# One matmul per sequence for the sample's scores and values, and stationary weights in the sample's down projection

## The diff under test

The queries are written into a tile with zeros in the other group's 64 partitions (QTZ), so that one matmul of 128 partitions scores both key groups of a sequence: 16 matmuls of 8 columns in place of 32 of 4. The values use all 128 columns, and the copy behind takes the half that belongs to each group. In the down projection the weights become stationary, 128x128 at a time, and the 16 samples move; the result is transposed, is summed over the two halves in SYT and is transposed back and added to the residual in a new task `sfin` in tile 2. One matmul with zeros closes each accumulation.

```diff
@@ timetable
     if t == RT + 1:
+        task(1, 2, "sfin")
         task(5, 5, "norm", "fs", 0, 0)
...
@@ ffn, TensorE
                 for q2, fl in enumerate(fls):
                     pe.wait_ge(*after("s_ffts", h, fl // 2))
-                    ins = e.matmul(ps[0:NSMP, :], FFTS[:, HF * h + fl, :], WF[:, p % NW, q2 * 512:(q2 + 1) * 512], start=(fl == 0), stop=(fl == HF - 1))
+                    for c in range(4):
+                        w = WF[:, p % NW, q2 * 512 + c * 128:q2 * 512 + (c + 1) * 128]
+                        ins = e.matmul(ps[:, c * NSMP:(c + 1) * NSMP], w, FFTS[:, HF * h + fl, :], start=(fl == 0 and c == 0), stop=False)
+                if pc == 5:
+
+                    ins = e.matmul(ps[:, 0:64], IDB[:, :], ZERO[:, :], start=False, stop=True)
                 if pc % 2:
                     ins.then_inc(*done("piece", p))
+
+        def sfin(k):
+            if k == 0:
+                pe.wait_ge(*after("s_add", 1, 1))
+                for dh in range(2):
+                    ps = take(("sy", dh), "s_y", dh)
+                    for c in range(4):
+                        ins = e.transpose(ps[0:NSMP, c * 128:(c + 1) * 128], SYT[:, dh, c, :], IDF[:, :])
+                    ins.then_inc(*done("s_yt", dh))
...
@@ smp, TensorE
-            if k in (6, 7, 8, 9):
-                half, g = divmod(k - 6, 2)
-                pe.wait_ge(*after("s_qts"))
+            if k in (6, 8):
+                half = (k - 6) // 2
+                pe.wait_ge(*after("s_qts", 1))
                 pe.wait_ge(*after(f"l_kct{half}", half))
-                ps = take(("s_sc", half, g), "s_sts", half, g)
-                r = slice(g * 64, (g + 1) * 64)
+                ps = take(("s_sc", half), "s_sts", half)
                 for b in range(8):
-                    ins = e.matmul(ps[:, 0:32].rearrange("p (c b) -> p c b", c=4)[:, :, b], KCT[half][r, b, :], QTS[r, :, 8 * half + b], start=True, stop=True)
-                ins.then_inc(*done("s_sc", half, g))
+                    ins = e.matmul(ps[:, 0:64].rearrange("p (c g b) -> p c g b", c=4, g=2)[:, :, :, b], KCT[half][:, b, :], QTZ[:, :, :, 8 * half + b], start=True, stop=True)
+                ins.then_inc(*done("s_sc", half))
...
-                ps = take(("s_pv",), "s_atts")
-                for g in range(2):
-                    r = slice(g * 64, (g + 1) * 64)
-                    o = ps[r, 0:64].rearrange("p (c b) -> p c b", c=4)
-                    for b in range(NSMP):
-                        e.matmul(o[:, :, b], VC[b // 8][:, b % 8, r], PTSS.rearrange("p (c g) b -> p c g b", g=2)[:, :, g, b], start=(b == 0), stop=False)
-                    ins = e.matmul(o, ZKV[:, 128 + g * 64:128 + (g + 1) * 64], PND[0:NSMP].rearrange("p (c g) b -> p c g b", g=2)[:, :, g, :], start=False, stop=True)
+                ps = take(("s_pv",), "s_atts", 1)
+                for b in range(NSMP):
+                    e.matmul(by_head(ps)[:, :, :, b], VC[b // 8][:, b % 8, :], PTSS.rearrange("p (c g) b -> p c g b", g=2)[:, :, :, b], start=(b == 0), stop=False)
+                ins = e.matmul(by_head(ps), ZKV[:, 128:256], PND[0:NSMP].rearrange("p (c g) b -> p c g b", g=2), start=False, stop=True)
                 ins.then_inc(*done("s_pv"))
...
@@ smp, ScalarE
-                e.copy(QTS, MB.of(("s_qt",))[:, 0:64].rearrange("p (c b) -> p c b", c=4)).then_inc(*done("s_qts"))
...
+                act.wait_ge(*after("s_qz"))
+                for g in range(2):
+                    r = slice(g * 64, (g + 1) * 64)
+                    e.copy(QTZ[r, :, g, :], MB.of(("s_qt",))[r, 0:64].rearrange("p (c b) -> p c b", c=4)).then_inc(*done("s_qts", g))
...
-                e.copy(ATTS, MB.of(("s_pv",))[:, 0:64].rearrange("p (c b) -> p c b", c=4)).then_inc(*done("s_atts"))
+                for g in range(2):
+                    r = slice(g * 64, (g + 1) * 64)
+                    e.copy(ATTS[r], by_head(MB.of(("s_pv",)))[r, :, g, :]).then_inc(*done("s_atts", g))
...
@@ adds, VectorE
-                x = XSMP[:, dh * 512:(dh + 1) * 512]
+                ps = MB.of(("sd", h, dh))[:, 0:64].rearrange("p (c b) -> p c b", c=4)
...
-                e.tensor_tensor(x, MB.of(("sd", h, dh))[0:NSMP, :], x, ALU.add).then_inc(*done("s_add", h, dh))
+                    e.tensor_tensor(SYT[:, dh], ps, SYT[:, dh], ALU.add).then_inc(*done("s_add", h, dh))
+                else:
+                    e.tensor_copy(SYT[:, dh], ps).then_inc(*done("s_add", h, dh))
+
+        def sfin(k):
+            for dh in range(2 if k == 1 else 0):
+                x = XSMP[:, dh * 512:(dh + 1) * 512]
+                dve.wait_ge(*after("s_yt", dh))
+                e.tensor_tensor(x, MB.of(("sy", dh))[0:NSMP, :], x, ALU.add).then_inc(*done("s_y", dh))
```

More of the change, by code:

```diff
@@ L26 @@
 SHARED = {
-    "pe_smp": ("s_front", "s_z", "s_bd", "s_qt", "s_sc", "s_st", "s_pt", "s_pv", "s_gram", "s_wo"),
+    "pe_smp": ("s_front", "s_z", "s_bd", "s_qt", "s_sc", "s_st", "s_pt", "s_pv", "s_gram", "s_wo", "s_yt"),
     "act_smp": ("s_xr", "s_gx", "s_zq", "s_zk", "s_qts", "s_sts", "s_s", "s_e", "s_en", "s_pts", "s_atts", "s_xcb", "s_th", "s_ea", "s_ea2", "s_be", "s_fth"),
-    "dve_smp": ("s_cv", "s_rb", "s_k1", "s_u1", "s_h0", "s_h", "s_u", "s_rec", "s_n", "s_sn", "s_d", "s_p", "s_pd", "s_res", "s_fy", "s_ffts", "s_add", "s_gr"),
-    "pool_smp": ("s_rv", "s_rs"),
+    "dve_smp": ("s_cv", "s_rb", "s_k1", "s_u1", "s_h0", "s_h", "s_u", "s_rec", "s_n", "s_sn", "s_d", "s_p", "s_pd", "s_res", "s_fy", "s_ffts", "s_add", "s_gr", "s_y"),
+    "pool_smp": ("s_qz", "s_rv", "s_rs"),
     "dve_prep": ("idb", "nsink", "der0", "der_c", "der", "bda_c", "bdx_c", "winc", "woutc"),
@@ L139 @@
 XSTG_SLOT = 10
+STAGE_AT = {}
 def timetable(t):
@@ L148, in task @@
     def task(start, stages, name, *args):
-        plan.append((start, stages, name, args))
+        plan.append((start, STAGE_AT.get((t, name), range(stages)), name, args))
     if t >= 1:
@@ L206, in timetable @@
     for j in range(NSLOT[t]):
-        side = [(name, j - start, *args) for start, stages, name, args in plan if 0 <= j - start < stages]
+        side = [(name, at.index(j - start), *args) for start, at, name, args in plan if j - start in at]
         ffn = [("ffn", j, t)] if 0 <= t < NT else []
@@ L264, in emit @@
     PW = sb("PW", [128, 2])
+    ZERO = sb("ZERO", [128, 64], BF16)
     RES = [sb(f"RES{i}", [128, 4, D]) for i in range(2)]
@@ L293, in emit @@
     STH = SZ[:, 176:208].rearrange("p (q b) -> p q b", q=2)
+    SYT = SZ[:, 208:336].rearrange("p (d c b) -> p d c b", d=2, c=4)
     by_batch = lambda ap: ap.rearrange("p (b k) -> p b k", b=8)
@@ L302, in emit @@
     PRD = XSTG[0:NSMP, 0:512].rearrange("p (c g d) -> p c g d", c=4, g=2)
+    QTZ = XSTG[:, 512:640].rearrange("p (c g b) -> p c g b", c=4, g=2)
     ZQ = SZ[0:NSMP, 0:512]
@@ L330, in emit, with by_head @@
     XNSLOT = norm_slots()
+    def by_head(bank):
+        return bank[:, 0:128].rearrange("p (c g b) -> p c g b", c=4, g=2)
     def bf(bank):
@@ L635, in smp @@
                 pe.wait_ge(*after("s_zq"))
-                ps = take(("s_qt",), "s_qts")
+                ps = take(("s_qt",), "s_qts", 1)
                 for c in range(4):
@@ L646, in smp @@
                 ins.then_inc(*done("s_bd"))
-            if k in (6, 7, 8, 9):
-                half, g = divmod(k - 6, 2)
-                pe.wait_ge(*after("s_qts"))
+            if k in (6, 8):
+                half = (k - 6) // 2
+                pe.wait_ge(*after("s_qts", 1))
                 pe.wait_ge(*after(f"l_kct{half}", half))
-                ps = take(("s_sc", half, g), "s_sts", half, g)
-                r = slice(g * 64, (g + 1) * 64)
+                ps = take(("s_sc", half), "s_sts", half)
                 for b in range(8):
-                    ins = e.matmul(ps[:, 0:32].rearrange("p (c b) -> p c b", c=4)[:, :, b], KCT[half][r, b, :], QTS[r, :, 8 * half + b], start=True, stop=True)
-                ins.then_inc(*done("s_sc", half, g))
+                    ins = e.matmul(ps[:, 0:64].rearrange("p (c g b) -> p c g b", c=4, g=2)[:, :, :, b], KCT[half][:, b, :], QTZ[:, :, :, 8 * half + b], start=True, stop=True)
+                ins.then_inc(*done("s_sc", half))
             if k in (11, 12):
                 n = k - 11
-                pe.wait_ge(*after("s_sts", 1, 1))
+                pe.wait_ge(*after("s_sts", 1))
                 ps = take(("s_st", n), "s_s", n)
@@ L673, in smp @@
                 pe.wait_ge(*after("l_vc1", 1))
-                ps = take(("s_pv",), "s_atts")
-                for g in range(2):
-                    r = slice(g * 64, (g + 1) * 64)
-                    o = ps[r, 0:64].rearrange("p (c b) -> p c b", c=4)
-                    for b in range(NSMP):
-                        e.matmul(o[:, :, b], VC[b // 8][:, b % 8, r], PTSS.rearrange("p (c g) b -> p c g b", g=2)[:, :, g, b], start=(b == 0), stop=False)
```

(30 more changed lines are left out.)

## The computation

```python
def _sample_attention(q, k, v, k_buf, v_buf, sinks):
    k_all = jnp.concatenate([k_buf.astype(k.dtype), k], axis=1)
    v_all = jnp.concatenate([v_buf.astype(v.dtype), v], axis=1)
    ...
    o = _sink_attention(q[:, None], k_all[:, None], v_all[:, None], mask, sinks)

def _layer(x, ...):
    xn = _rmsnorm(x, norm1_g)
    z = jnp.einsum('btd,de->bte', xn, w_in)
    ...
    h = x + jnp.einsum('bte,ed->btd', mix, w_out)
    hn = _rmsnorm(h, norm2_g)
    ff = jax.nn.silu(jnp.einsum('btd,df->btf', hn, w_gate)) * jnp.einsum('btd,df->btf', hn, w_up)
    y = h + jnp.einsum('btf,fd->btd', ff, w_down)
```

## Where the time went without the edit

| what | before |
|---|---|
| time, median of 3 runs (range) | 828.78 us (827.74 to 829.15) |
| profiled execution: time, span of its slowest core | 828.02 us, 826.5 us |
| spans of the 8 cores | 817.3 to 826.5 us |
| busy: TensorE, VectorE, ScalarE, GpSimd | 745.3, 455.9, 369.3, 192.6 us |
| 150 to 172 us (sample scores): TensorE busy, clock, DMA | 21.68 of 22 us, 1.00, 0.79 |
| 400 to 430 us (sample down, first half): the same | 29.04 of 30 us, 1.00, 0.60 |
| 500 to 530 us (sample down, second half): the same | 29.79 of 30 us, 1.00, 0.46 |

### Profiler output for the unedited kernel

The page is one execution under the profiler, slowest core; times in us unless marked ns, Lnnn a source line. Parts: engine busy times, 40 slices in busy tenths (PEclk is TensorE's granted clock), DMA queues, the critical chain, the costliest instruction groups (busy, mean ns, idle before and its releaser), DMA issues.

```text
span 826.5 us, 14805 instructions; the slowest of 8 cores (817.3 to 826.5 us)
## 1 busy us (share of the span) xinstructions
PE 745.3 (90%) x4584; PEld 366.8 (44%) x4668; DVE 455.9 (55%) x913; ACT 369.3 (45%) x666; POOL 192.6 (23%) x374
## 2 busy tenths in 40 slices
PE   1876399998989899999899999999889999999994
PEld 1433355555534454555345454444444444444441
DVE  3788752649347554476466563465756553633433
ACT  5487644483537452365546352356644432310102
POOL 2061711233145341223143131012031010100001
PEclk9986689999899999999999999999999999999997
DMA  8996222775878997399756674356733333845432
GB/s 243 310 233 151 62 92 40 129 155 86 199 127 168 169 210 154 76 260 241 166 128 156 170 199 109 122 201 199 161 111 121 115 107 121 258 141 165 153 115 102
DMA packets 61340, 128.61 MB, mean 156 GB/s; under 512 B 7648, under 2 KB 10880, under 8 KB 61104
## 3 DMA queue, kind: packets, MB, share of 16 engines
q1 hardware_dynamic: 46432, 101.84, 39.8%
q0 software_dynamic: 14832, 25.83, 21.1%
HBM read 127.48 MB, written 28.12 MB: 188 GB/s over the span
## 4 chain that ended last, share of the span: by engine, by line
PE 70%; issue 7%; DVE 7%; ACT 6%; DMA 5%; POOL 3%; SPq 1%; DVEq 0%; POOLq 0%; ACTq 0%
PE FB L572 29%; PE FB L601 15%; PE MB L432 7%; PE MB L541 5%; DMA wf_scr<-WF 3%; DMA RES<-w_in 2%; DVE XC L967 2%; PE MB L612 1%; ACT P L796 1%; PE MB L511 1%; PE MB L424 1%; PE FB L590 1%; PE MB L552 1%; PE MB L654 1%; DVE MB L999 1%
## 5 line engine op out<-in xcount | busy, mean ns | idle before, releaser
L572 PE MATMUL FB<-XT,WF 128*128 128x512 bf16 x1369 | 316.1, 379 | 3.3 <-issue 1.0
L572 PEld LDWEIGHTS FB<-XT,WF 128*128 128x128 bf16 x1408 | 133.8, 98 | 158.3 <-issue 6.3
L601 PE MATMUL FB<-WF,FFT 128*128 128x512 bf16 x640 | 152.5, 384 | 3.6 <-DVE RES L1062 2.1
L828 ACT ACTIVATE TH<-FB 128x512 f32<-128x512 f32 x88 | 52.6, 598 | 172.6 <-PE FB L572 171.8
L1053 DVE SCALAR_TENSOR_TENSOR TH<-TH,FB 128x512 f32<-128x512 f32 x88 | 60.3, 685 | 125.7 <-PE FB L572 124.8
L1255 POOL DMA_DIRECT2D WF<-w_ffn x102 | 58.2, 573 | 209.3 <-PE FB L572 58.5
L601 PEld LDWEIGHTS FB<-WF,FFT 128*128 128x128 bf16 x660 | 62.3, 99 | 77.6 <-issue 12.7
L1062 DVE TENSOR_TENSOR RES<-FB,RES 128x512 f32<-128x512 f32 x64 | 42.2, 690 | 65.7 <-PE FB L601 54.3
L432 PE MATMUL MB<-XT,WIN 128*128 128x512 bf16 x316 | 77.1, 385 | 0.8 <-issue 0.2
L1184 POOL TENSOR_SCALAR SM<-SM 128x1 f32<-128x1 f32 (+1 forms) x68 | 15.8, 232 | 234.6 <-ACT JUNK L721 222.3
L1055 DVE SCALAR_TENSOR_TENSOR FFT<-FB,TH 128x512 bf16<-128x512 f32 x88 | 60.9, 692 | 9.4
(11 more groups left out here) (242 smaller groups left out, 891.7 us busy)
## 6 DMA issues: line engine op xcount, KB each, us to landing
WF<-wf_scr SPq DMA_DIRECT2D x162, 256.0 KB, 2.9
WF<-w_ffn POOLq DMA_DIRECT2D x94, 256.0 KB, 6.3
wf_scr<-WF SPq DMA_DIRECT2D x64, 256.0 KB, 7.2
RES<-xp SPq DMA_DIRECT2D x16, 512.0 KB, 7.7
y_p<-RES SPq DMA_DIRECT2D x16, 512.0 KB, 4.8
RES<-w_in SPq DMA_DIRECT2D x14, 512.0 KB, 7.1
XSTG<-xp SPq DMA_DIRECT2D x9, 512.0 KB, 7.5
RES<-w_out SPq DMA_DIRECT2D x8, 512.0 KB, 5.8
```

What stands on the lines that cost most here:

```text
L572: ins = e.matmul(FB[ib][:, :], w, XT2[:, c, :], start=(c == 0), stop=(c == 7))
L601: ins = e.matmul(FB[s][:, :], FFT[:, fl * 512 + s * 128:fl * 512 + (s + 1) * 128], w, start=(fl == 0), stop=(fl == HF - 1))
L828: e.activation(TH[:, f % 2, :], FB[2 * fl % 4][:, :], AF.Tanh, scale=0.5).then_inc(*done("th", t, f))
```

## Expected

TensorE was taken to bound both stretches with sample work. Gains of 5, 3.9 and 2 us less 1.5 us added made 9.4 us; about four fifths, 7.5 us, gave 821.3 us, 8 in 10 between 816.5 and 826.

## Measured

The kernel now needs 0.74% less time.

| | before | after |
|---|---|---|
| time, median of 5 runs (range) | 828.78 us (827.74 to 829.53) | 822.73 us (819.61 to 827.41) |
| ratio, 95% interval | | 0.9926 (0.990 to 0.9951) |
| profiled execution: time, span of its slowest core | 828.02 us, 826.5 us | 819.61 us, 818.1 us |
| median span of the 8 cores | 822.45 us | 816.35 us |
| TensorE busy, slowest core | 745.3 us | 731.5 us |

The kernel became 6.05 us faster. The profiled execution after is the fastest of its five, so its 8.4 us against the execution before are more than the median gives.

What follows compares the result with a forecast made beforehand.

Steps and rivals of the forecast that it cites:

- The down projection: Sample's down projection: 44 wide matmuls, 13.5 us, become 176 small ones, 5.4 us plus 3.4 us of tails; gain near 5 us.
- a tail of 0.14 us: Down projection: about 0.14 us (169 less 30 ns) added after each of 24 pieces, 3.4 us in all.
- The scores: Sample's attention scores: 64 fp32 passes costing 7.8 us are halved at 0.12 us each, leaving 3.9 us; gain 3.9 us.
- the opening sentence: Both stretches with sample work: TensorE is busy nearly all the time, so its time taken out should mostly come off the end.
- The one fifth: Whole sum of 9.4 us: about four fifths kept, 7.5 us, since first-tile attention waits for ScalarE and VectorE.
- The values: Sample's attention values: 32 passes, 3.8 us; 1 us gained at equal clock, up to 2 us more from clock; 2 counted.
- The additions: Added work: eight fp32 transposes, four matmuls with zeros and some small copies, costing about 1.5 us.
- The strongest way to a slower kernel: Down projection's 176 weight loads cost their full 96 ns, 17 us, and values keep their clock loss: near 830.5 us; slower 0.06.

## Afterwards

### Why the prediction was right

The forecast was a gain of 7.5 us to 821.3 us; measured were 6.05 us and 822.73 us. The main cause of the gain is the down projection with stationary weights: with it alone the kernel took 823.23 us against 827.75 us, and with scores and values alone 828.38 us, no gain at all (ratio 0.9988 to 1.0013). So the direction and the size came out, but with luck in the size: the term of the down projection was 3.3 us too small, and those of the scores and values together over 4 us too large.

**The down projection, forecast at 5 us: right in mechanism, mis-sized.** It gained 8.3 us in its own two stretches (31.7 to 28.0 us, and 29.5 to 24.95 us, on every core). The forecast charged a tail of 0.14 us for each of the 24 pieces, 3.4 us in all, to the new form. That was the failed step: the next matmuls start under the tail, so a piece of eight small matmuls costs 0.21 us from start to start where the two wide ones cost 0.53 us. It also missed that the prompt's eight matmuls behind a piece became 0.11 us faster (1.83 to 1.72 us). The Trainium skill ("Trainium Kernel Development and Optimization", section "Performance Expectations") calls matmul busy time a bad metric for how close a kernel is to roofline, because matmuls are pipelined. The pipelining shows here too: the gain is 4.7 us by busy time and 8.3 us from start to start.

**The scores, forecast at 3.9 us: right on TensorE, wrong at the end.** TensorE was through 4.3 us sooner (21.3 to 17.0 us), but 3.1 us of it came back as waits for ScalarE and VectorE before the sample's values (25.4 to 28.5 us, with TensorE's idle time there up from 2.1 to 5.1 us). The failed step is the opening sentence, that time taken out of TensorE should mostly come off the end: "busy nearly all of the time" holds before the change, and says nothing of how far behind TensorE the next engine is. In tile 0 ScalarE was right behind: it works there without a gap, with four table loads of 1.28 us in under 10 us. With most of the score matmuls left out altogether the stretch fell by only 0.2 us more. The one fifth taken off for such waits was far too little for this part.

**The values, forecast at 2 us, 1 us of it from the clock: not borne out.** The stretch from the values to the sample's output projection is 32.1 us against 32.4 us, within its spread of 3 to 5 us between cores, and with scores and values alone it was 33.0 us. At equal clock there was less to gain than the 1 us counted: on three cores whose clock held longer all 64 passes took 4.1 us before, 32 wide ones at the pace of the scores would take 3.7 us (an estimate from the scores' busy time), and they take 4.0 to 5.3 us. The granted clock falls as before, and the seven FFN matmuls behind still take 3.19 us on the slowest core. With 15 of the 16 cached values' matmuls left out, a new wait of 3.23 us for ScalarE stood in their place, and the stretch was still 30.1 us.

**The additions, forecast at 1.5 us: about right.** The eight closing transposes cost 1.0 us, the matmuls with zeros some hundredths each beside the next work; from the last down matmul to the end 0.6 us were added on two cores and 1.6 us on six.

**What the forecast did not see** is a debt in tile 1. TensorE now arrives early enough that one load of prompt rows, asked for three slots ahead, is late on six of eight cores. ScalarE waits for it (up to 1.81 us), TensorE behind ScalarE (up to 2.40 us in place of 0.68), and on two of eight cores the granted clock fell after that wait, so that the stretch between the two halves of their down projection took 64.8 and 65.3 us instead of 62.3. One of the two was the slowest core of the profiled execution, by 0.4 us. With that load asked for two slots sooner all eight cores took 61.9 us, and the time was 819.28 us (ratio 0.9874 to 0.9913, against 0.990 to 0.9951 for the change as it stands), so a gain in time is likely and not certain.

**The strongest way to a slower kernel**, weight loads of 96 ns that do not overlap, did not come: eight matmuls with eight new weight blocks take 0.21 us, although each load is shown as 96 ns long. Its 830.5 us also do not come out of its own terms: 3.5 us more for the loads and 1.5 us added, less 3.9 us for the scores and 1 us for the values at equal clock, make 828.9 us without the tails and 832.3 us with them.

That the times after spread more (819.61 to 827.41 us against 827.74 to 829.53 us) goes with the spread between cores: in the slowest of the five one core took 825.9 us and the next 818.7 us. Which core is slowest changes from run to run, and why is open.

### What to carry to other kernels

Price a small matmul group from start to start of the work around it, not from its busy time, and look at what the group does to the one behind it. A busy engine bounds a stretch only as long as nobody is close behind it: before counting a saving, look in that stretch at the gaps of the engines that TensorE's list will wait for next; here a ScalarE without a gap turned most of the saving into waits. And when an engine gets faster by several microseconds, ask again of each load that was timed in its slots whether it still lands in time.

### What the runs showed of the hardware

A wait alone does not foretell the clock. After the same place in tile 1 the granted clock fell behind waits of TensorE of 1.96 and 2.40 us in the whole change, and behind 3.40 and 3.78 us with scores and values left out; but in the kernel with the down projection alone a wait of 3.02 us passed without a fall (the eight matmuls behind it took 1.89 us). Core 4 of the whole change in the 6 us behind its wait (busy time by engine, TensorE first; then the granted clock, 0.72, a mixture of the levels 1.2 and 2.4 GHz, the DMA share and GB/s):

```profile
437.00:443.00 6.00, 5.81 (x33) 2.86 (x34) 3.26 (x7) 2.69 (x8) 0.36 (x2) 0.72 0.98 236
```

ScalarE's table loads take 1.28 us each. The Trainium skill gives 1283 ns for the load and adds 1380 ns for a drain ("ScalarE: Activation LUTs", section "What ACT_TABLE_LOAD costs"); the first agrees, the second is not seen here: the load at 168.63 us is followed by its function at 169.92 us, and the load at 174.69 us starts 0.02 us after the functions of 173.59 us end.
